# The gate and up products of the first feed-forward, computed as seven block products instead of eight

**Profile.** The page is one execution under the profiler, slowest core; times in us unless marked ns, Lnnn a source line. Parts: engine busy times, 40 slices in busy tenths (PEclk is TensorE's granted clock), DMA queues, the critical chain, the costliest instruction groups (busy, mean ns, idle before and its releaser), DMA issues. The chain is left out here.

```text
span 1904.9 us, 23268 instructions
## 1 busy us (share of the span) xinstructions
PE 1827.2 (96%) x9070; PEld 1517.7 (80%) x9070; DVE 662.6 (35%) x1110; ACT 698.9 (37%) x1355; POOL 829.2 (44%) x537
## 2 busy tenths in 40 slices
PE   6999999999999999999989989999998999999998
PEld 5998776778877888888768978887887878888886
DVE  2443333351433110011038438983204233303322
ACT  3233344232333232222236228873423333313322
POOL 2444222234442444444336428982651244444442
PEclk9999999999999999999989989999999999999999
DMA  6232111212352323332324320003441223233331
GB/s 219 78 89 62 47 48 51 56 53 80 98 177 71 95 94 94 100 100 93 107 71 136 102 62 28 1 1 100 133 133 34 67 82 106 90 96 92 104 107 45
DMA packets 222876, 161.87 MB, mean 85 GB/s; under 512 B 9768, under 2 KB 197296, under 8 KB 222768
## 3 DMA queue, kind: packets, MB, share of 16 engines
q1 hardware_dynamic: 221712, 159.32, 28.2%
q10 hardware_dynamic: 1056, 1.06, 0.2%
HBM read 156.15 MB, written 2.11 MB: 83 GB/s over the span
## 5 line engine op out<-in xcount | busy, mean ns | idle before, releaser
L306 POOL TENSOR_TENSOR w_low<-ring,w_high 128x1024 fp32r<-128x1024 f32 (+2 forms) x303 | 682.1, 2257 | 935.6 <-ACT w_high L298 935.6
L319 PE MATMUL psum<-hT,w_high 128*128 128x512 f32 x1232 | 491.8, 399 | 9.8 <-PEq L183 6.1
L321 PE MATMUL psum<-hT,w_low 128*128 128x512 f32 x1232 | 485.0, 394 | 0.0
L320 PE MATMUL psum<-hL,w_high 128*128 128x512 f32 x1232 | 484.9, 394 | 0.0
L298 ACT ACTIVATE w_high<-ring 128x1024 fp32r<-128x1024 f32 (+2 forms) x303 | 296.8, 981 | 507.9 <-PE psum L321 507.8
L319 PEld LDWEIGHTS psum<-hT,w_high 128*128 128x128 f32 x1232 | 235.0, 191 | 63.5 <-issue 11.6
L321 PEld LDWEIGHTS psum<-hT,w_low 128*128 128x128 f32 x1232 | 234.2, 190 | 50.5
L320 PEld LDWEIGHTS psum<-hL,w_high 128*128 128x128 f32 x1232 | 234.9, 191 | 47.1
L319 PE MATMUL psum<-w_high,hT 128*128 128x512 f32 (+2 forms) x384 | 132.9, 346 | 7.2 <-POOL w_low L306 3.3
L319 PE MATMUL psum<-w_high,ffn_act 128*128 128x512 f32 x352 | 139.1, 395 | 0.0
L320 PE MATMUL psum<-w_low,ffn_act 128*128 128x512 f32 x352 | 138.9, 395 | 0.0
(11 more groups left out here) (363 smaller groups left out, 2564.1 us busy)
## 6 DMA issues: line engine op xcount, KB each, us to landing
ring<-in_w_in SPq DMA_DIRECT2D x58, 512.0 KB, 3.8
ring<-in_ffn_w_up SPq DMA_DIRECT2D x44, 512.0 KB, 3.8
ring<-in_w_gate SPq DMA_DIRECT2D x22, 512.0 KB, 3.8
ring<-in_w_up SPq DMA_DIRECT2D x22, 512.0 KB, 3.9
ring<-in_w_down SPq DMA_DIRECT2D x20, 512.0 KB, 3.6
ring<-in_ffn_w_down SPq DMA_DIRECT2D x20, 512.0 KB, 3.7
ring<-in_nsa_w_in SPq DMA_DIRECT2D x18, 512.0 KB, 3.8
ring<-in_ca_wkv SPq DMA_DIRECT2D x16, 512.0 KB, 3.8
```

Source lines behind the costliest of these rows:

```text
L306: nc.gpsimd.tensor_tensor(tile_view(w_low, n, SPLIT), tile_view(ring, n, RING), tile_view(w_high, n, SPLIT), ALU.subtract).then_inc(w_lo, 1)
L319: nc.tensor.matmul(ps, lhsT=sh, rhs=mh, start=first, stop=False)
L320: nc.tensor.matmul(ps, lhsT=sh, rhs=ml_, start=False, stop=False)
L321: return nc.tensor.matmul(ps, lhsT=sl, rhs=mh, start=False, stop=last)
```

**Timings so far.**

- median of three runs: 1906.7 us (1906.37 to 1907.32)
- the profiled execution, by the same clock: 1906.78 us
- its span in the profile: 1904.9 us
- TensorE busy: 1827.2 us, 96%
- VectorE busy: 662.6 us, 35%
- ScalarE busy: 698.9 us, 37%
- GpSimd busy: 829.2 us, 44%
- mean granted TensorE clock: 0.979 of full speed
- first up stage, 600 to 719 us: TensorE, VectorE, ScalarE, GpSimd busy: 119.00, 14.28, 34.42, 50.75 us; clock 1.00
- second up stage, 766 to 886 us: the same: 120.00, 13.49, 32.89, 52.79 us; clock 1.00

**Computes.**

```python
# first block, after its mixers
h = rms_norm(x, ffn_norm[l])
act = jax.nn.silu(jnp.einsum('bsd,df->bsf', h, w_gate[l])) * jnp.einsum('bsd,df->bsf', h, w_up[l])
x = x + jnp.einsum('bsf,fd->bsd', act, w_down[l])
...
# second block: the same with one weight for both and a causal convolution of three taps on the gate
gate, val = jnp.split(h @ w_up, 2, axis=-1)
return (jax.nn.silu(causal_dwconv(gate, conv_w)) * val) @ w_down
```

**Modification.** For 20 of the 22 feature tiles of the first feed-forward (all but the first two) the gate and up products are one product of a 2 x 2 block matrix (gate and up rows by the two halves of the model width) with another (those halves by two halves of the tokens). It is computed by Strassen's scheme in Winograd's form: seven block products of 128 features by 512 of the width by 256 tokens, each 12 matmuls of 256 columns. One such tile pair is called a round here. Per round VectorE forms four sums of weight blocks (S1 to S4, 128 x 512 each) and seven combinations of the products (128 x 256 each, PSUM with SBUF or with PSUM results already taken out). ScalarE takes seven high parts of 128 x 512, GpSimd six low parts of that size and VectorE the seventh (S1), in place of two of 128 x 1024 on each of ScalarE and GpSimd; ScalarE also copies the first product out of PSUM. The weight buffers are used as six places of 128 x 512. Four sums of token blocks (T1 to T4) with high and low parts are made once, while the two plain feature tiles run. The multiply of silu by the up product now reads SBUF alone. The second feed-forward keeps the old code under the names plain_ffn and plain_ffn_stage.

```diff
+        HALF = S // 2
+        OPERANDS = ("A11", "S2", "S1", "S3", "A12", "A22", "S4")
+        SUMS = {"S1": 1, "S3": 2, "S2": 3, "S4": 4}
+        STEPS = {"U2": 1, "U3": 2, "C22": 3, "U4": 4, "C11": 5, "C21": 6, "C12": 7}
+        LOWS = {"A11": 1, "S2": 2, "S3": 3, "A12": 4, "A22": 5, "S4": 6}
...
+            def add_three(self, v, r):
+                src = lambda name: self.source(r, name)
+                wait_loaded(v, seven_at[r])
+                wait_loaded(v, seven_at[r] + 1)
+                if r:
+                    v.wait_ge(u_low_v, r)
+                    v.wait_ge(u_low, 6 * (r - 1) + LOWS["S3"])
+                nc.vector.tensor_tensor(src("S1"), src("A21"), src("A22"), ALU.add).then_inc(u_sums, 1)
+                nc.vector.tensor_tensor(src("S3"), src("A11"), src("A21"), ALU.subtract).then_inc(u_sums, 1)
+                v.wait_ge(u_sums, 4 * r + SUMS["S1"])
+                nc.vector.tensor_tensor(src("S2"), src("S1"), src("A11"), ALU.subtract).then_inc(u_sums, 1)
+            def add_last(self, v, r):
+                src = lambda name: self.source(r, name)
+                if r:
+                    v.wait_ge(u_low, 6 * (r - 1) + LOWS["S4"])
+                v.wait_ge(u_sums, 4 * r + SUMS["S2"])
+                nc.vector.tensor_tensor(src("S4"), src("A12"), src("S2"), ALU.subtract).then_inc(u_sums, 1)
+            def high(self, a, r, name):
+                j, run = OPERANDS.index(name), run_of[r]
+                i = 7 * (r - run["round"]) + j
+                if name in SUMS:
+                    a.wait_ge(u_sums, 4 * r + SUMS[name])
+                else:
+                    wait_loaded(a, seven_at[r] + (name == "A22"))
+                if i < 6:
+                    a.wait_ge(w_used, run["tile"] - SPLIT + i // 2 + 1)
+                else:
+                    a.wait_ge(u_used, 7 * r + j - 5)
+                nc.scalar.activation(operand_place(w_high, r, j), self.source(r, name), ACT.Copy).then_inc(u_high, 1)
+            def low(self, g, r, name):
+                j = OPERANDS.index(name)
+                g.wait_ge(u_high, 7 * r + j + 1)
+                nc.gpsimd.tensor_tensor(operand_place(w_low, r, j), self.source(r, name), operand_place(w_high, r, j),
+                                        ALU.subtract).then_inc(u_low, 1)
+            def low_by_vector(self, v, r):
+                j = OPERANDS.index("S1")
+                v.wait_ge(u_high, 7 * r + j + 1)
+                nc.vector.tensor_tensor(operand_place(w_low, r, j), self.source(r, "S1"), operand_place(w_high, r, j),
+                                        ALU.subtract).then_inc(u_low_v, 1)
...
+                    for f in range(plain, FG):
+                        r = seven_of(f)
+                        a_, b_, c_ = out_of(f)
+                        if f >= 2:
+                            pe.wait_ge(acted, f - 1)
+                        else:
+                            vacant(pe, f)
+                        def seventh(operand, other, to, last=False):
+                            wh, wl = seven.operand(pe, r, operand)
+                            if other[0] == "B":
+                                d, tk = token_half(other)
+                                mh, ml_ = hT[:, d, tk], hL[:, d, tk]
+                            else:
+                                mh, ml_ = th[:, int(other[1]) - 1], tl[:, int(other[1]) - 1]
+                            for k in range(4):
+                                mm = product(to, (wh[:, k, :], wl[:, k, :]), (mh[:, k, :], ml_[:, k, :]), k == 0, k == 3)
+                                if last and k == 0:
+                                    mm.then_inc(w_used, 2)
+                            mm.then_inc(u_used, 1)
+                        seventh("A11", "B11", a_)
+                        seventh("S2", "T2", b_)
+                        seventh("S1", "T1", c_)
+                        pe.wait_ge(combined, 7 * r + STEPS["U2"])
+                        seventh("S3", "T3", b_)
+                        pe.wait_ge(first_out, r + 1)
+                        seventh("A12", "B21", a_)
+                        pe.wait_ge(combined, 7 * r + STEPS["U3"])
+                        seventh("A22", "T4", b_)
+                        pe.wait_ge(combined, 7 * r + STEPS["U4"])
+                        seventh("S4", "B22", c_, True)
...
+                    for f in range(FG + 1):
+                        r, more = seven_of(f), is_seven(f + 1)
+                        if is_seven(f):
+                            seven.high(a, r, "A22")
+                        if f >= 1 and taps is None:
+                            silu(f - 1)
+                        elif f >= 1:
+                            first_tap(f - 1)
+                        if is_seven(f):
+                            a.wait_ge(u_used, 7 * r + 1)
+                            if r:
+                                a.wait_ge(combined, 7 * (r - 1) + STEPS["C11"])
+                            nc.scalar.activation(first, out_of(f)[0], ACT.Copy).then_inc(first_out, 1)
+                            seven.high(a, r, "S4")
+                        elif f < FG:
+                            split_high(a, n0 + 2 * plain)
+                            for i in (0, 2, 1, 3) if f == 0 else ():
+                                a.wait_ge(t_sum, (1, 3, 2, 4)[i])
+                                nc.scalar.activation(th[:, i], raw_[i], ACT.Copy).then_inc(t_high, 1)
+                        if more:
+                            seven.high(a, r + 1, "A11")
+                        elif f == FG - 1:
+                            state["high"] = n0 + 2 * FG
+                            split_high(a, n0 + 2 * FG + 1)
+                        if f >= 1 and taps is not None:
+                            silu(f - 1)
+                        if more:
+                            seven.high(a, r + 1, "S2")
+                        if f >= 1:
+                            high_part(f - 1)
+                        if more:
+                            seven.high(a, r + 1, "S1")
+                        if f < plain and taps is not None:
+                            a.wait_ge(w_used, n0 + 2 * f + 1)
+                            nc.scalar.activation(g[:, f % 2, 2:], bank[sets[f % 2][0]][:, :], ACT.Copy).then_inc(copied, 1)
+                        if more:
+                            seven.high(a, r + 1, "S3")
+                            seven.high(a, r + 1, "A12")
+                        elif f == FG - 1:
+                            split_high(a, n0 + 2 * FG + 2)
+                    split_high(a, n0 + 2 * FG + SPLIT)
...
+                    def token_sums():
+                        v.wait_ge(ready.norm.low, 2 * NT)
+                        b11, b22, b12, b21 = raw_
+                        for to, q in ((b11, "B11"), (b12, "B12"), (b22, "B22"), (b21, "B21")):
+                            d, tk = token_half(q)
+                            ins = nc.vector.tensor_tensor(to, hT[:, d, tk], hL[:, d, tk], ALU.add)
+                        link(ins)
+                        nc.vector.tensor_tensor(b11, b12, b11, ALU.subtract).then_inc(t_sum, 1)
+                        nc.vector.tensor_tensor(b12, b22, b12, ALU.subtract).then_inc(t_sum, 1)
+                        v.wait_ge(t_sum, 2)
+                        nc.vector.tensor_tensor(b22, b22, b11, ALU.subtract).then_inc(t_sum, 1)
+                        v.wait_ge(t_sum, 3)
+                        nc.vector.tensor_tensor(b21, b21, b22, ALU.subtract).then_inc(t_sum, 1)
+                        for j, i in enumerate((0, 2, 1, 3)):
+                            v.wait_ge(t_high, j + 1)
+                            nc.vector.tensor_tensor(tl[:, i], raw_[i], th[:, i], ALU.subtract).then_inc(t_low, 1)
...
+                    for f in range(FG + 1):
+                        r = seven_of(f)
+                        if plain and f == 0:
+                            token_sums()
+                        if f >= 1 and taps is not None:
+                            conv(f - 1)
+                        if is_seven(f):
+                            c11, c12, c21, c22 = quarters_of(f)
+                            a_, b_, c_ = out_of(f)
+                            v.wait_ge(u_used, 7 * r + 2)
+                            v.wait_ge(first_out, r + 1)
+                            if f >= 2:
+                                v.wait_ge(acted if taps is None else convd, f - 1)
+                            nc.vector.tensor_tensor(c12, b_, first, ALU.add).then_inc(combined, 1)
+                        if is_seven(f + 1):
+                            seven.add_three(v, r + 1)
+                        if f >= 1:
+                            gated(f - 1)
+                        if is_seven(f):
+                            v.wait_ge(u_used, 7 * r + 4)
+                            if f >= 2:
+                                v.wait_ge(low, f - 1)
+                            v.wait_ge(combined, 7 * r + STEPS["U2"])
```

(185 more changed lines are left out.)

90 lines of the change are left out of this document (added).

**Forecast.** TensorE was taken to bound both up stages. A round of about 10.35 us gains 0.55 us, 11 us in all; less perhaps 2 us for token sums and stage changes, net 9 us: 1898 us, 8 times in 10 between 1888 and 1911.

**After the run.** New time over old: 1.0128, so slower.

The changed kernel takes 1931.35 us (median of 4 runs, 1930.56 to 1932.36), the kernel before beside it 1907.01 us. The ratio is 1.0128 with a 95% interval of 1.0111 to 1.0146: 24 us slower. The profiled execution has a span of 1929.6 us for 1904.9 us before.

A forecast was written before the change was run, and what follows sets the result against it.

The forecast's parts named there:

- TensorE: 84 matmuls of 256 columns: TensorE in the up stages: a round's matmuls take 10.0 us, removing 0.9 us a round, 18 us over 20 rounds.
- the token sums and the changes into and out of the down stages: Twelve double-size VectorE operations within the two plain tiles, plus the changes around the down stages: perhaps 2 us lost.
- VectorE: seven operations of 128 x 512 at 1.1 us and seven combinations at 0.35 us: VectorE's work in a round: about 10.1 us, equal to TensorE's new round.
- Overlap: GpSimd's six half-size low parts, about 7.8 us a round, run beside VectorE's two-input SBUF operations most of the time.
- A stall of 0.3 us a round at the combinations: TensorE waits within a round for three VectorE combinations, with three weight sums and a multiply between the first two: 0.3 us.
- The other side: Every VectorE SBUF operation falls beside GpSimd's; VectorE sets the pace at 11.4 us a round: 1920 us; chance of slower 0.19.

**Why the prediction was wrong.**

It forecast 1898 us (1888 to 1911) and a gain; the kernel takes 1931.35 us, 24 us more than the 1907.01 us before. A round, one product of gate and up by the seven block products, was forecast at 10.35 us and takes 12.4. Point by point:

- **TensorE: 84 matmuls of 256 columns, 10.0 us a round in place of 10.9.** Right. With GpSimd's low parts cut to 4 of their 512 columns a round took 9.99 us and the kernel 1888.81 us, 17 us less than the 1905.75 us of the kernel before beside it, where the forecast was 18 us without other losses. That puts what the token sums and the changes into and out of the down stages cost at about 1 us, forecast at 2.
- **VectorE: seven operations of 128 x 512 at 1.1 us and seven combinations at 0.35 us, 10.1 us a round.** This step failed. The combinations were right, but the seven with both inputs in SBUF took 1.25 us on average, from the start of one to the start of the next or to its own end. Their price beside GpSimd was taken from one row, 1.23 us, as if it were a slowdown. It is a wait for a whole GpSimd instruction and 0.55 us behind it: 1.78 us for an operation that is ready when GpSimd has just begun. VectorE's round came to 11.4 us.
- **Overlap.** The same step treated GpSimd's 7.8 us and VectorE's operations as side by side. They exclude each other, so they add up, and the sum has to be compared with TensorE's 10.0 us. With the best order tried it is 11.10 us a round, with both engines' turns end to end. That kernel took 1908.24 us, 0.12% more than the kernel before.
- **A stall of 0.3 us a round at the combinations.** Mis-sized: TensorE waited for the second combination of a round up to 1.8 us, 26.0 us over the two stages, since two weight sums that took up to 1.78 us each stand ahead of it on VectorE.
- **What closes the round.** Left out, and so put at nothing: VectorE's last combination, ScalarE's silu, ScalarE's copy of the first product and VectorE's next first combination are a loop, in which VectorE idles 1.03 us. VectorE's 11.4 us and this make the 12.4 us of the round. With the copy put ahead of silu the kernel took 1912.95 us in place of 1931.35.
- **The other side, named at 1920 us** (all of VectorE's SBUF operations beside GpSimd's, 11.4 us a round) had the right engine and VectorE's right total, but got there by luck: it priced all seven at 1.23 us, where the trace has a mix of 0.68 and up to 1.78 us. It also lacked ScalarE's 1.0 us.

The main cause of the 24 us: VectorE's seven two-input SBUF operations a round and GpSimd's six low parts exclude each other, each waiting for a whole instruction of the other. Cutting GpSimd's low parts to 4 of 512 columns, with nothing else changed, gave 42 us back (1888.81 us); moving that work onto VectorE, which then has 13 such operations, gave 36 us back (1895.72 us, 0.55% faster than the kernel before); having GpSimd do each low part as two instructions of half the size gave 20 us back (1910.90 us). The order of the instructions and ScalarE's place in the loop account for what lies over the sum of the turns: with three combinations moved up in VectorE's order and ScalarE's copy ahead of silu the kernel took 1908.24 us, 23 us less than 1931.35.

TensorE's half clock explains little of it. In the changed kernel TensorE runs six stretches of 3.4 us at 1.2 GHz, each behind repeated waits of 1.8 us (16 matmuls 0.21 us apart in place of 0.12), so 1.5 us each at most. Four of them lie in rounds that can be compared: one round was 12.2 us (from 636.60 us), three were 12.6 us (from 673.65, 844.00 and 881.46 us), and the other steady rounds are 12.4. The wait that follows shrinks to between 0.45 and 0.88 us in all four: the turns set the pace, and a slower TensorE mostly hides in them. With the first copy ahead of silu the granted clock is 1.00 in all rounds of both up stages, and steady rounds still take 11.2 to 11.4 us.

**What to carry to other kernels.**

A scheme that saves TensorE an eighth of its columns pays in elementwise work; add up, for a round, what VectorE does with two SBUF inputs and all that GpSimd does with SBUF inputs, as one resource, and compare that sum with TensorE's new round before anything else. Where the sum is too large, moving GpSimd's share onto VectorE can win although VectorE then does more: here VectorE did each such operation in 0.6 us and GpSimd in 1.2, and the move took the kernel from 1931.35 to 1895.72 us. A stretched duration in a trace can mean two things: if its end stays at a fixed distance from the end of the other engine's instruction (0.55 us here), it is a turn and not a slowdown, and one row of it does not give the worst case, which is a wait for one whole instruction of the other engine.

**What the runs showed of the hardware.**

- Every 128 x 512 float32 operation of VectorE with both inputs in SBUF that began during a GpSimd low part, in 60 us of the changed kernel, ended 0.54 to 0.56 us after it, whatever it was (sum, multiply or low part; 23 of them). Those with an input in PSUM kept 0.40 to 0.43 us for 128 x 256 throughout.
- Beside GpSimd instructions of 128 x 4 the same operations of VectorE kept 0.68 to 0.69 us.
- A low part of 128 x 512 took GpSimd 1.28 to 1.30 us alone and up to 1.75 us when it began during a VectorE operation with two inputs in SBUF; it then ended 1.13 to 1.16 us after that one. Two halves of 128 x 256 let VectorE in between, at 1.22 us for most VectorE operations.
- With 256 columns a matmul starts 0.119 us after the one before it, with 512 columns 0.227 us: half the columns cost 52% of the time.
